# Attention steps of six key tiles and two three-bank score buffers in a hybrid decoder layer on eight cores

## The diff under test

A step takes six key tiles instead of four, so one exponential runs over up to 1536 columns; the last step of a turn takes what is left (two, four or six tiles; 128 columns fewer for the diagonal). The score buffers become two of three banks, and the SBUF buffers of the exponentials three of 1536 columns. The scores of a step now wait for the exponential two steps before (three before). The halo turn keeps its two steps of 1024 columns. The sum of the modulation weights is put after the middle step of its turn.

```diff
--- before.py
+++ after.py
@@ -1026,7 +1026,7 @@
             KX = [t[0:96, 0:S] for t in HEADS]
             QX = [t[0:96, S:S + NQ] for t in HEADS]
             VX = [t[:, S + NQ:S + NQ + 64 * 65].rearrange("p (t d) -> p t d", d=65) for t in HEADS]
-            PP = [sb("PP%d" % i, [128, 1024], BF16) for i in range(4)]
+            PP = [sb("PP%d" % i, [128, 1536], BF16) for i in range(3)]
             AO = [sb("AO%d" % i, [128, 2, 64]) for i in range(NAO)]
             JS = sb("JS", [128, 64])
             ZB = sb("ZB", [96, 128], BF16)
@@ -1041,7 +1041,7 @@
             TMP2 = WDF[:, 1792:2048].rearrange("p (c j) -> p c j", c=2)
             ACCM = WDF[:, 2048:2304]
             IDF2 = WDF[:, 2304:2432]; ONF = WDF[:, 2432:2560]
-            SB = [ps("SB%d" % i, [128, 1024]) for i in range(3)]
+            SB = [ps("SB%d" % i, [128, 1536]) for i in range(2)]
             OBF = [ps("OB%d" % i, [128, 512]) for i in range(2)]
             OB = [t[:, 0:130].rearrange("p (q d) -> p q d", q=2) for t in OBF]
 
@@ -1049,6 +1049,14 @@
             turns = [-1]
             for i in range(NP // 2):
                 turns += [NP - 1 - i, i]
+
+
+            def count(i):
+                return 2 if i < 0 else (4 * (i + 1) + 5) // 6
+
+            def tiles(i, j):
+                return range(6 * j, min(6 * j + 6, 4 * i + 4))
+
             steps = []
             ends = {}
             head_end = {}
@@ -1056,7 +1064,7 @@
             for h in range(8):
                 for i in turns:
                     turn[(h, i)] = len(turn)
-                    for j in range(2 if i < 0 else i + 1):
+                    for j in range(count(i)):
                         steps.append((h, i, j))
                     ends[(h, i)] = len(steps)
                 head_end[h] = len(steps)
@@ -1086,7 +1094,7 @@
             rest_at = dict(zip(rest_places, pieces[16:]))
             piece_head = [ada_places[g][0] for g in range(16)] + [rest_places[g][0] for g in range(26)]
             down_at = dict(zip([(7, i) for i in turns if i >= 4], range(11)))
-            sum_at = {ends[k] - (k[1] + 1) + (2 * k[1]) // 3: g for k, g in ada_at.items()}
+            sum_at = {ends[k] - count(k[1]) + count(k[1]) // 2: g for k, g in ada_at.items()}
             mod_turn = {turn[k]: g for k, g in ada_at.items()}
 
             done2 = {}
@@ -1151,9 +1159,9 @@
                         hb = h % 2
                         if n == 0 or steps[n - 1][0] != h:
                             e.wait_ge(hd_in[hb], 64 * (h // 2 + 1))
-                        if n >= 3:
-                            e.wait_ge(p_ok, n - 2)
-                        s = SB[n % 3]
+                        if n >= 2:
+                            e.wait_ge(p_ok, n - 1)
+                        s = SB[n % 2]
                         if i < 0:
                             for tt in range(32):
                                 tile = j * 32 + tt
@@ -1165,15 +1173,17 @@
                                 ins = e.matmul(dst, lhsT=KX[hb][0:96, tile * 128:(tile + 1) * 128], rhs=QX[hb][0:96, NP * 256:NQ], start=not diag, stop=True)
                         else:
                             qc = slice(i * 256, (i + 1) * 256)
-                            for t in range(2 if j == i else 4):
-                                ins = e.matmul(s[:, t * 256:(t + 1) * 256], lhsT=KX[hb][0:96, j * 512 + t * 128:j * 512 + (t + 1) * 128], rhs=QX[hb][0:96, qc], start=True, stop=True)
-                            if j == i:
-                                ka = slice(j * 512 + 256, j * 512 + 384)
-                                kb = slice(j * 512 + 384, j * 512 + 512)
-                                e.matmul(s[:, 512:768], lhsT=KX[hb][0:64, ka], rhs=QX[hb][0:64, qc], start=True, stop=False)
-                                e.matmul(s[:, 512:640], lhsT=IDB[:], rhs=TRI[:], start=False, stop=True)
-                                e.matmul(s[:, 768:896], lhsT=KX[hb][0:64, kb], rhs=QX[hb][0:64, i * 256 + 128:(i + 1) * 256], start=True, stop=False)
-                                ins = e.matmul(s[:, 768:896], lhsT=IDB[:], rhs=TRI[:], start=False, stop=True)
+                            for c, kt in enumerate(tiles(i, j)):
+                                keys = slice(kt * 128, (kt + 1) * 128)
+                                lo = c * 256
+                                if kt < 4 * i + 2:
+                                    ins = e.matmul(s[:, lo:lo + 256], lhsT=KX[hb][0:96, keys], rhs=QX[hb][0:96, qc], start=True, stop=True)
+                                elif kt == 4 * i + 2:
+                                    e.matmul(s[:, lo:lo + 256], lhsT=KX[hb][0:64, keys], rhs=QX[hb][0:64, qc], start=True, stop=False)
+                                    e.matmul(s[:, lo:lo + 128], lhsT=IDB[:], rhs=TRI[:], start=False, stop=True)
+                                else:
+                                    e.matmul(s[:, lo:lo + 128], lhsT=KX[hb][0:64, keys], rhs=QX[hb][0:64, i * 256 + 128:(i + 1) * 256], start=True, stop=False)
+                                    ins = e.matmul(s[:, lo:lo + 128], lhsT=IDB[:], rhs=TRI[:], start=False, stop=True)
                         ins.then_inc(s_ok, 1)
 
                     def pv(n):
@@ -1188,18 +1198,18 @@
                             e.wait_ge(w_ok, mod_turn[o - 1] + 1)
                         if i < 0:
                             for tt in range(32):
-                                ins = e.matmul(ob[0:NH, 0, 0:65], lhsT=PP[n % 4][:, tt * 32:(tt + 1) * 32], rhs=vx[:, j * 32 + tt, :],
+                                ins = e.matmul(ob[0:NH, 0, 0:65], lhsT=PP[n % 3][:, tt * 32:(tt + 1) * 32], rhs=vx[:, j * 32 + tt, :],
                                                start=j == 0 and tt == 0, stop=j == 1 and tt == 31)
                         else:
                             if j == 0:
                                 e.matmul(OBF[o % 2][:, 0:130], lhsT=ZB[:], rhs=KX[h % 2][:, 0:130], start=True, stop=False)
-                            for kt in range(4):
-                                own_late = j == i and kt == 3
+                            for c, kt in enumerate(tiles(i, j)):
+                                own_late = kt == 4 * i + 3
                                 for qh in range(2):
                                     if own_late and qh == 0:
                                         continue
-                                    col = 768 if own_late else kt * 256 + qh * 128
-                                    ins = e.matmul(ob[:, qh, 0:65], lhsT=PP[n % 4][:, col:col + 128], rhs=vx[:, j * 4 + kt, :],
+                                    col = c * 256 + (0 if own_late else qh * 128)
+                                    ins = e.matmul(ob[:, qh, 0:65], lhsT=PP[n % 3][:, col:col + 128], rhs=vx[:, kt, :],
                                                    start=False, stop=own_late)
                         ins.then_inc(pv_ok, 1)
 
@@ -1222,10 +1232,10 @@
                     for n in range(total):
                         h, i, j = steps[n]
                         e.wait_ge(s_ok, n + 1)
-                        if n >= 4:
-                            e.wait_ge(pv_ok, n - 3)
-                        w = 896 if j == i else 1024
-                        e.activation(out=PP[n % 4][:, 0:w], in_=SB[n % 3][:, 0:w], func=AF.Exp, scale=0.125).then_inc(p_ok, 1)
+                        if n >= 3:
+                            e.wait_ge(pv_ok, n - 2)
+                        w = 1024 if i < 0 else 256 * len(tiles(i, j)) - (128 if j == count(i) - 1 else 0)
+                        e.activation(out=PP[n % 3][:, 0:w], in_=SB[n % 2][:, 0:w], func=AF.Exp, scale=0.125).then_inc(p_ok, 1)
 
                 @block.vector
                 def _(e):
```

## The program it belongs to

```python
gate = einsum('bhsd,bhnd->bhsn', q, k_mean)          # q against the mean key of each 256-key block
gate = where(past, gate, -inf)
top_v, top_i = top_k(gate, 3)                        # three past blocks and the query's own
mask = valid[..., None] & (k_pos <= q_pos[:, None, None])
s = where(mask, einsum('bhqd,bhqnkd->bhqnk', qc, kg) * scale, -inf)
p = softmax(s)
out = einsum('bhqnk,bhqnkd->bhqd', p, vg)
```

## The kernel as it stood

| | before |
|---|---|
| time, median of 3 | 3181.88 us (3181.74 to 3183.71) |
| profiled execution, its own time | 3178.16 us |
| span of the slowest core in it | 3175.8 us |
| PE, PEld busy | 2770.5 us (87%), 1804.3 us (57%) |
| ACT busy | 2298.5 us (72%) |
| DVE, POOL busy | 1642.2 us (52%), 674.8 us (21%) |

### Its profile

One profiled execution on the slowest core, in us unless ns is written; L12 is line 12 of the kernel. 1 busy time (PEld: TensorE's weight loads), 2 busy tenths in 40 slices (PEclk: granted clock), 3 DMA queues, 4 the chain that ended last, 5 costly groups with the idle time before them and its releaser, 6 DMA issues. The chain is left out here.

```text
span 3175.8 us, 76075 instructions; the slowest of 8 cores (3158.9 to 3175.9 us)
## 1 busy us (share of the span) xinstructions
PE 2770.5 (87%) x26151; PEld 1804.3 (57%) x26151; DVE 1642.2 (52%) x3846; ACT 2298.5 (72%) x3398; POOL 674.8 (21%) x830
## 2 busy tenths in 40 slices
PE   6777777787828999999899999599999999999998
PEld 3344443443416666666666666366666666666665
DVE  2777676777723242312111113267667666766665
ACT  2887888888738999989999999455555555555554
POOL 0424343333400010111111001022222222222222
PEclk9888888889958999999999999799999999999999
DMA  9322221211153333344320213201211111111100
GB/s 283 107 83 75 78 89 60 85 62 57 44 94 98 90 86 78 108 119 130 87 58 11 46 36 104 81 25 40 71 38 38 38 38 38 48 64 38 38 15 28
DMA packets 156226, 222.59 MB, mean 70 GB/s; under 512 B 11344, under 2 KB 120528, under 8 KB 154512
## 3 DMA queue, kind: packets, MB, share of 16 engines
q1 hardware_dynamic: 149056, 208.33, 22.9%
q0 software_dynamic: 4352, 8.46, 0.9%
q10 hardware_dynamic: 2448, 0.94, 0.1%
HBM read 165.14 MB, written 52.58 MB: 69 GB/s over the span
## 5 line engine op out<-in xcount | busy, mean ns | idle before, releaser
L1228 ACT ACTIVATE PP<-SB 128x1024 bf16<-128x1024 f32 (+1 forms) x1104 | 1008.9, 1101 | 62.0 <-PE SB L1169 46.9
L1575 ACT ACTIVATE ACC<-PU,FCB,FCW 128x256 f32<-128x256 f32 x704 | 395.5, 564 | 519.1 <-PE PU L1484 517.5
L1484 PE MATMUL PU<-HT,WUP 128*128 128x258 bf16 x5632 | 718.3, 274 | 13.6 <-DVE ACC L1657 6.8
L1484 PEld LDWEIGHTS PU<-HT,WUP 128*128 128x128 bf16 x5632 | 537.4, 98 | 209.9 <-issue 60.9
L1169 PE MATMUL SB<-HEAD 96*128 96x256 bf16 x4096 | 642.8, 277 | 8.2 <-issue 8.2
L1652 DVE SCALAR_TENSOR_TENSOR ACC<-PU,FCW,ACC 128x256 f32<-128x256 f32 x704 | 339.5, 483 | 353.6 <-ACT ACC L1575 353.1
L1202 PE MATMUL OB<-HEAD,PP 128*128 128x65 bf16 x8576 | 451.4, 195 | 43.9 <-issue 11.9
L1202 PEld LDWEIGHTS OB<-HEAD,PP 128*128 128x128 bf16 x8576 | 361.5, 98 | 202.0 <-issue 186.8
L1729 POOL TENSOR_TENSOR ACTT<-ACC 128x256 bf16<-128x256 f32 x352 | 256.3, 728 | 855.8 <-ACT ACC L1579 853.4
L1255 DVE RECIPROCAL RD<-OB 128x2 f32<-128x2 f32 x128 | 21.8, 170 | 662.5 <-PE OB L1202 662.2
L1169 PEld LDWEIGHTS SB<-HEAD 96*128 96x128 bf16 x4096 | 330.4, 98 | 39.3 <-issue 6.5
(11 more groups left out here) (200 smaller groups left out, 3114.9 us busy)
## 6 DMA issues: line engine op xcount, KB each, us to landing
X<-xs SPq DMA_DIRECT2D x16, 2048.0 KB, 10.9
STG<-w_up SPq DMA_DIRECT2D x22, 1024.0 KB, 5.5
STG<-w_ada SPq DMA_DIRECT2D x16, 1024.0 KB, 7.3
XD<-xs SPq DMA_DIRECT2D x16, 1024.0 KB, 5.7
out<-XD SPq DMA_DIRECT2D x16, 1024.0 KB, 5.0
STG<-w_down SPq DMA_DIRECT2D x11, 1024.0 KB, 5.2
GT<-w_in SPq DMA_DIRECT2D x8, 1024.0 KB, 16.2
KT_s<-KT SPq DMA_DIRECT2D x16, 512.0 KB, 2.9
```

Of the source, the lines that this page charges most:

```text
L1228: e.activation(out=PP[n % 4][:, 0:w], in_=SB[n % 3][:, 0:w], func=AF.Exp, scale=0.125).then_inc(p_ok, 1)
L1484: ins = e.matmul(PU[n % 3][:, 0:258], lhsT=WUP[:, kc, lo:lo + 128], rhs=HT3[q % 2][:, kc, :], start=kc == 0, stop=kc == 7)
L1575: e.activation(out=ACC[k % 3][:, half, :], in_=PU[n % 3][:, 0:256], func=AF.Identity, scale=FCW[:, mm, 0:1], bias=FCB[:, mm:mm + 1]).then_ ...
```

## Measured

New time over old: 1.0158, so slower.

The changed kernel is slower: its ratio to the kernel before is 1.0158, with a 95% interval of 1.0134 to 1.0183, some 50 us: it took 3231.46 and 3236.03 us. The profiled execution is the first of these, and its slowest core spans 3229.9 us, against 3178.16 and 3175.8 us before. In some executions of every kernel half of the chip or all of it runs at a lower granted clock and the time is some per cent longer (3383 us and more for the changed kernel); the times and ratios compared here leave these out.

A forecast was written before the change was run, and what follows sets the result against it. The prediction took ScalarE to bound the attention stage at full clock. It summed 24 us gained and 35 lost to 11 slower, shaded to 8: 3190 us, 8 times in 10 within 3166 to 3212.

The forecast's parts named there:

- ScalarE sets the pace at full clock: Attention stage: ScalarE sets the pace while TensorE has its full clock, busy 98.48 us of 100 at clock 1.00.
- Saving of 24 us (18 to 30) from 320 exponentials fewer: Attention stage: a head's steps fall from 138 to 98, each saved instruction worth 55 to 95 ns; columns stay.
- Loss of 35 us from waits: Attention stage, two score buffers: ScalarE waits 20 us after 384-column ends, 7 after 896-column ends, 8 at head changes.
- The chain from one exponential's end to the exponential two steps later: Attention stage: six score matmuls span about 0.82 us, with the signals near 0.95, starting only when exponential n is done.
- A 384-column end: Last step of 40 turns: exponential of about 0.4 us, leaving ScalarE idle some 0.5 us each, 20 us in all.
- an 896-column end: Last step of 48 turns: exponential of about 0.8 us, leaving ScalarE idle near 0.14 us each, 7 us.
- Under a full exponential that hides: Attention stage: a full exponential of about 1.35 us covers the next scores and signals, near 0.95 us.
- changes of head: Eight places in attention where 72 small matmuls meet one step less of lead: about 1 us each, 8 us.
- The rival: Attention stage: scores come within short exponentials, or throttled stretches shrink; whole saving stays, 3158 us; chance of faster 0.3.

## Looking back

### Why the prediction had the direction and missed the size

**Main cause of the result.** The changed kernel is some 50 us slower (3231.46 and 3236.03 us). It pays for wider steps with the third score buffer, and that buffer is worth more than the instructions it saves. With six-tile steps and three buffers (the scores of two tiles in six left out, all work the same) the kernel took 3161.1 us, 18 us less than the 3179.0 of the kernel before, measured with it; with four-tile steps and two buffers it took 3272.25 us, 93 us more. In the attention stage the third buffer is worth 67 us at six tiles (mean of the eight cores, 64 and 75 on two of them), wider steps with three buffers 17, and the change lost 49.

**ScalarE sets the pace at full clock: right.** It was busy 98.48 us of 100 before. That is why each of its waits is paid in full.

**Saving of 24 us (18 to 30) from 320 exponentials fewer: right in kind, too high.** Back to back at full clock, exponentials of 1024 columns start 0.903 us apart (759 of 820 distances in the kernel before) and those of 1536 columns 1.330, which gives 0.834 ns a column and 0.049 us apiece, 16 us in all; the prediction had 0.055 to 0.095 us apiece. The run with three buffers and six tiles saved 18. The Trainium skill, page "ScalarE: Activation LUTs", section "What ACT_TABLE_LOAD costs", states 0.833 ns a column, with which the traces agree, and 186 ns apiece of which 93 overlap; the 0.049 us measured here is less than the 0.093 that leaves, and the measurement decides.

**Loss of 35 us from waits: right in kind, a little over half its size.** Counted as the stage's length beyond back-to-back exponentials, the loss grew from 88 to 151 us on core 0, by 64 us. (The 1,114,112 columns of a core at 0.834 ns and 0.049 us for each exponential ask 983 us before and 968 after; the stage, from the start of its first exponential to the end of its last, took 1070.9 and 1118.9.) Loss and saving together, 64 less 16, give the 48 us by which the stage grew. The step that failed is this term, in two places. Mean distance from start to start of neighbouring exponentials, at full clock, on the slowest core of each run:

| exponential, and the one after it | change | same steps, three buffers |
|---|---|---|
| 1536, 1536 | 1.354 us (x494) | 1.352 us |
| 384, 1536 | 1.245 us (x32) | 0.448 us |
| 896, 1536 | 1.089 us (x36) | 0.810 us |
| 1536, 1408 (diagonal) | 1.692 us (x40) | 1.436 us |
| 1536, 896 (diagonal) | 1.508 us (x39) | 1.330 us |

1. *The chain from one exponential's end to the exponential two steps later was put at 0.95 us: 0.82 us of scores and 0.13 of signals.* It is 1.22 us: TensorE starts 0.26 us after ScalarE goes over to its next exponential (for 0.11 of these the record of the old one still runs), the six matmuls span 0.81 us, and ScalarE starts 0.15 us after them. What the prediction called signals costs 0.41 us, three times the estimate. A 384-column end, 0.37 us long back to back, therefore lost 1.245 - 0.37 = 0.88 us in place of 0.5 (35 us over 40 turns, forecast 20), and an 896-column end 1.089 - 0.80 = 0.29 in place of 0.14 (14 us over 48, forecast 7).
2. *"Under a full exponential that hides" took all score steps for plain ones.* A step with the diagonal replaces two of its six matmuls by four that change between 64 and 128 rows. The diagonal exponential started 1.692 us after the one before it, which takes 1.33 us and should cover the scores: 0.36 us x 40, and 0.18 us x 48 where the diagonal step has 896 columns, 23 us where the forecast had none. With those two tiles over 96 rows the waits before 1408 columns went from 8.7 to 0.1 us and the stage became 15.3 us shorter; some 7 us came back as longer waits after the 896-column ends.

These terms come to 72 us. The kernel before had some 12 us of waits before its turn-end exponentials too (0.10 us each at full clock), which leaves 60 of the 64 us. The small rest lies at changes of head, forecast at 8, and in stretches at half clock, where the split was not measured.

**The rival, that the scores come in time, or half-clock stretches shrink, and 3158 us results: wrong for this change, right for what it names first.** With a third buffer the scores came in time, and that run took 3161.1 us. The stretches at half clock did not shrink.

**Not the cause.** *The short ends:* with every 384-column end turned into two ends of four tiles the ratio to the kernel before was 1.0154, against 1.0158 for the change; the waits moved to the diagonal exponentials. *The clock:* the stage spent 62.2 us at half clock (mean of the eight cores) before and after. *Three SBUF buffers in place of four:* waits for the values come to 3.7 to 8.2 us on the three cores looked at, and the run with three score buffers, which also had three SBUF buffers, kept the saving.

### What to carry to other kernels

Fewer and larger buffers of the same total size are not the same pipeline: with two, the producer's whole chain (hand-over, work, hand-over) must fit under one step of the consumer, with three under two. Work it out for the slowest producer step under the shortest consumer step beside it, and take both hand-overs from the timeline: from the start of the consumer's next instruction to the producer's start, and from the producer's end to the consumer's start. (Counted from the end of the consumer's record the first would be 0.15 us here in place of 0.26, since that record runs on beside the next.) At 0.05 us saved per instruction, one uncovered chain of 0.3 to 0.9 us undoes six to eighteen of them.

### What the runs showed of the hardware that was not expected

A matmul over 64 rows between matmuls over 128 cost TensorE about 0.1 us at each change: starts 0.19, 0.17 and 0.15 us apart (256, 128 and 128 columns) became 0.11, 0.06 and 0.05 when the contraction ran over 96 rows, where TensorE passed between 96 and 128 rows without such a pause. The Trainium skill, page "TensorEngine Tiling (Array Packing)", section "Key Properties", says that changing the tiling mode drains TensorE; the trace agrees if a contraction over 64 rows runs in another mode than one over 96 or 128, which the profile does not show. The price measured here is 0.1 us a change.

An exponential whose scores come just in time overlaps less with the one before: with two buffers and four tiles the mean record fell from 1119 to 1022 ns, and yet the distance from start to start grew from 0.903 us to 0.920 (377 of 830) or 0.997 (401). Delays too short to be counted as idle time still cost: the idle time before the exponentials grew by 49 us (62.0 to 111.1), the stage by 95 us (1069.9 to 1165.0, the slowest core of each run).
